# First stage of a hybrid encoder step: the sum of squares of the next block's inputs as two fp32r products, after unit 10

### Which function is being tuned?

```python
def rms_norm(x, g):
    xf = x.astype(jnp.float32)
    y = xf * lax.rsqrt(jnp.mean(xf * xf, axis=-1, keepdims=True) + EPS)
    return (y * g.astype(jnp.float32)).astype(x.dtype)

def project_mix_inputs(h, g_mix, w_in, q_gain, k_gain):
    u = rms_norm(h, g_mix)
    z = u @ w_in                      # 1024 -> 2560 columns
    q, k, v, a, b = jnp.split(z, ...)
    q = rms_norm(q.reshape(shp), q_gain)
    k = rms_norm(k.reshape(shp), k_gain)
    v = v.reshape(shp)
    glu = a * jax.nn.sigmoid(b)
    return q, k, v, glu
```

### What does the change do?

The sum of the next block's squares, `ssum`, is split in a high part (`zsh[:, 0]`, by ScalarE after the root of r48, in unit 10's place) and a low part (`zsl`, by VectorE after the reciprocal of r48). `sum_x` multiplies both with ones in fp32r instead of `ssum` with ones in fp32. It stands behind unit 10 in every block (before: behind unit 9 in the first block, behind unit 8 in the others), so the root and the reciprocal of the norm stand in unit 11's place. `ones_r` is an fp32r copy of the ones, made once by ScalarE.

```diff
+        ones_r = sb("ones_r", [P, P], F32R)
...
         def summed_at(bi):
-            return 9 if bi == 0 else 8
+            return 10
...
+            nc.scalar.activation(ones_r[:, :], c["ones"][:, :], ACT.Copy).then_inc(sel_in, 1)
...
                     nc.scalar.activation(r48[:, :], ps_ss[0:48, 0:N], ACT.Sqrt, scale=1.0 / HD,
                                          bias=c["eps"][0:48, :]).then_inc(ss_sd, 1)
+                    if bi + 1 < NB:
+                        act.wait_ge(x_add, (KD - 1) * (bi + 1))
+                        nc.scalar.activation(zsh[:, 0, :], ssum[:, :], ACT.Copy).then_inc(parts_done, 1)
...
                     nc.vector.reciprocal(r48[:, :], r48[:, :]).then_inc(ss_r, 1)
+                    if bi + 1 < NB:
+                        dve.wait_ge(parts_done, 2 * bi + 2)
+                        nc.vector.tensor_tensor(zsl[:, :], ssum[:, :], zsh[:, 0, :].bitcast(F32), ALU.subtract).then_inc(parts_done, 1)
...
             def sum_x(bi):
-                pe.wait_ge(x_add, (KD - 1) * bi)
+                pe.wait_ge(sel_in, 6)
+                pe.wait_ge(parts_done, 1 + 2 * bi)
                 pe.wait_ge(rs_sd, bi)
-                nc.tensor.matmul(ps_rs[:, 0:N], c["ones"][:, :], ssum[:, :], start=True, stop=True).then_inc(rs_mm, 1)
+                nc.tensor.matmul(ps_rs[:, 0:N], ones_r[:, :], zsh[:, 0, :], start=True, stop=False)
+                nc.tensor.matmul(ps_rs[:, 0:N], ones_r[:, :], zsl[:, :], start=False, stop=True).then_inc(rs_mm, 1)
```

More of the change, by code:

```diff
@@ L254, in project @@
         vec_in, made, filled, shaped, sel_in = (sem(n) for n in ("vec_in", "made", "filled", "shaped", "sel_in"))
-        w_in, w_first, hi_first = c["w_in"], sem("w_first"), sem("hi_first")
+        w_in, w_first, parts_done = c["w_in"], sem("w_first"), sem("parts_done")
         FIRST, REST = slice(0, 2 * P), slice(2 * P, KD * P)
@@ L563, in _ @@
                     act.wait_ge(w_first, 16)
-                    nc.scalar.activation(w_hi[:, 0, 0:2, :], w_raw[0][:, 0:2, :], ACT.Copy).then_inc(hi_first, 1)
+                    nc.scalar.activation(w_hi[:, 0, 0:2, :], w_raw[0][:, 0:2, :], ACT.Copy).then_inc(parts_done, 1)
                 if k % 2 == 0:
@@ L625, in low @@
                 if i == 0:
-                    pool.wait_ge(hi_first, 1)
+                    pool.wait_ge(parts_done, 1)
                     pool.wait_ge(sq_first[1], KD // 2)
@@ L864, in first_units @@
                             if k == 0:
-                                pe.wait_ge(hi_first, 1)
+                                pe.wait_ge(parts_done, 1)
                             if k == 2:
```

### Where does the old version spend its time?

How to read it: one execution, slowest core, us unless ns; L and a number is a source line. 1 busy time by engine, 2 the same in 40 slices (tenths; PEclk the granted TensorE clock), 3 DMA queues, 4 the chain that set the end, 5 groups by cost and what they waited for, 6 DMA issues and landing times.

```text
span 2590.6 us, 39959 instructions
## 1 busy us (share of the span) xinstructions
PE 2570.5 (99%) x13924; PEld 2498.8 (96%) x13924; DVE 1842.5 (71%) x3385; ACT 1266.0 (49%) x2283; POOL 624.3 (24%) x701
## 2 busy tenths in 40 slices
PE   9999999999999999999999999999999999999999
PEld 8999999999999999999999999999999999999999
DVE  4555569988888888777756877889538765766557
ACT  5444368888864223443334443423446443443465
POOL 6222234121122233323323323333300011111000
PEclk9999999999999999999999999999999999999999
DMA  5667798888678998898988898899896566665676
GB/s 204 214 214 244 234 360 280 281 288 277 198 246 254 296 304 285 302 346 287 316 313 310 277 335 308 306 324 322 294 327 186 161 191 184 186 199 176 201 235 186
DMA packets 316884, 677.13 MB, mean 261 GB/s; under 512 B 37485, under 2 KB 174573, under 8 KB 316141
## 3 DMA queue, kind: packets, MB, share of 16 engines
q1 hardware_dynamic: 295324, 603.78, 70.3%
q0 software_dynamic: 21360, 70.80, 7.6%
HBM read 512.19 MB, written 164.29 MB: 261 GB/s over the span
## 4 chain that ended last, share of the span: by engine, by line
PE 86%; DVE 5%; DMA 4%; ACT 2%; issue 2%; SPq 1%; POOL 0%; DVEq 0%; ACTq 0%; POOLq 0%
PE psum L198 52%; PE psum L2575 25%; PE psum L1585 3%; PE psum L1560 2%; DMA x<-in_w_gu 1%; DVE y L3187 1%; PE psum L1547 1%; PE psum L1548 1%; DMA a_cr<-in_cache 1%; DVE wres L3140 1%; DVE ul L685 0%; DMA o_y<-c_top 0%; ACT wres L3008 0%; DMA a_room<-in_w_in 0%; DMA x<-in_w_down 0%
## 5 line engine op out<-in xcount | busy, mean ns | idle before, releaser
L198 PE MATMUL psum<-uh,wres 128*128 128x416 f32 x3936 | 1118.3, 355 | 6.8 <-DVE ul L3204 2.0
L198 PEld LDWEIGHTS psum<-uh,wres 128*128 128x128 f32 x3936 | 737.0, 188 | 20.4 <-issue 3.9
L198 PE MATMUL psum<-ul,wres 128*128 128x416 f32 x1968 | 688.0, 350 | 0.0
L3008 ACT ACTIVATE wres<-x 128x1024 fp32r<-128x1024 f32 (+2 forms) x234 | 268.6, 1148 | 637.3 <-PE psum L198 562.6
L198 PE MATMUL psum<-wres 128*128 128x416 f32 x2304 | 448.0, 352 | 1.7 <-DVE wres L3140 0.6
L198 PEld LDWEIGHTS psum<-wres 128*128 128x128 f32 x2304 | 430.2, 188 | 9.5 <-issue 2.6
L2575 PE MATMUL psum<-wres 128*128 128x416 f32 x2104 | 426.1, 351 | 0.7 <-DVE c_top L2494 0.5
L2575 PEld LDWEIGHTS psum<-wres 128*128 128x128 f32 x2104 | 393.4, 188 | 6.5 <-issue 1.5
L198 PEld LDWEIGHTS psum<-ul,wres 128*128 128x128 f32 x1968 | 370.4, 188 | 6.4 <-issue 1.4
L3187 DVE SCALAR_TENSOR_TENSOR y<-c_top,vec,y 128x416 f32<-128x416 f32 (+1 forms) x600 | 335.5, 627 | 0.8
L1741 ACT ACTIVATE wres<-c_top 128x512 fp32r<-128x512 f32 (+1 forms) x302 | 181.4, 602 | 131.8 <-PE psum L2575 49.3
(11 more groups left out here) (314 smaller groups left out, 3651.1 us busy)
## 6 DMA issues: line engine op xcount, KB each, us to landing
x<-in_w_gu SPq DMA_DIRECT2D x132, 512.0 KB, 5.2
wres<-w_gu_lo SPq DMA_DIRECT2D x88, 512.0 KB, 6.1
c_top<-w_gu_sums SPq DMA_DIRECT2D x136, 256.0 KB, 3.1
x<-in_w_down SPq DMA_DIRECT2D x48, 704.0 KB, 6.3
w_gu_sums<-c_top POOLq DMA_DIRECT2D x60, 512.0 KB, 5.8
w_gu_lo<-wres SPq DMA_DIRECT2D x44, 512.0 KB, 6.5
c_top<-in_w_gu POOLq DMA_DIRECT2D x88, 256.0 KB, 5.8
wres<-w_down_lo SPq DMA_DIRECT2D x32, 704.0 KB, 7.4
```

Of the source, the lines that this page charges most:

```text
L198: mm = nc.tensor.matmul(out, w[wp](kw), u[up](ku), start=first and n == 0 and j == 0, stop=last and n == len(kts) - 1 and j == 2)
L3008: nc.scalar.activation(whi[v % 2][:, 0:kts, :], raw[v % 2][:, 0:kts, :], ACT.Copy).then_inc(hi_done, 1)
```

### What were the times without the change?

| what | before |
|---|---|
| time, median of 3 (lowest to highest) | 2589.0 us (2588.7 to 2592.37) |
| span of the profiled execution | 2590.6 us |
| TensorE (PE) busy | 2570.5 us, 99% |
| VectorE (DVE) busy | 1842.5 us, 71% |
| ScalarE (ACT) busy | 1266.0 us, 49% |
| GpSimd (POOL) busy | 624.3 us, 24% |
| chain that ended last, share of PE | 86% |

### What was expected?

The prediction took TensorE to bound the first stage. Block losses of 0.85 + 1.15 + 1.75 + 1.75 made +5.5 us, nothing later giving it back: 2594.3 us, range 2589.5 to 2598.

### Faster or slower?

The kernel needs nearly the same time, 0.33% more.

| what | before | after |
|---|---|---|
| time, median (lowest to highest), 5 runs each on one chip | 2590.34 us (2588.7 to 2592.37) | 2598.6 us (2595.58 to 2605.23) |
| ratio after to before, 95% interval | | 1.0033 (1.0022 to 1.0044) |
| span of the profiled execution | 2590.6 us | 2596.3 us |
| PE busy | 2570.5 us | 2571.8 us |
| DVE busy | 1842.5 us | 1833.3 us |

The kernel became slower, by 8.3 us in the medians; the interval of the ratio is 5.7 to 11.4 us. Busy times say nothing about it: they moved by little, and VectorE's even fell. What tells is where TensorE starts the same piece of work. Units 9, 10 and 11 and the next block's unit 0 are each followed by four transposes (L837 before, L847 after), a mark that both traces have.

The account below looks back on a forecast made before the run.

Parts of the forecast that it names:

- The saving of 0.33 us per sum: TensorE, first stage, four times: one fp32 sum of 0.70 us becomes two fp32r products of 0.38 us, 1.3 us in all.
- 0.75 us of wait for the low part: After unit 10, second block: TensorE ready at 129.36, VectorE's low part at about 130.05 behind r48's reciprocal, 0.75 us idle.
- Later splits and later copy of v at the blocks' ends: Norm's reciprocal in unit 11's slot: splits end at 140.9, not 137.25; blocks three and four also wait for v's copy.
- The sum of 0.85 + 1.15 + 1.75 + 1.75 = 5.5 us: TensorE's losses in the first to fourth block, +5.5 us in all; the second's 1.15 has the saving counted.
- Nothing later: After the four blocks' losses, nothing later gives the +5.5 us back; no further loss was counted.
- TensorE stays the bound, nothing gives it back: After the first stage TensorE remains the bound, so the whole +5.5 us stays in the kernel's time.

### Why was the prediction wrong?

The forecast was slower, at 2594.3 us with a range to 2598.0; measured were 2598.6 us. The direction was right and the time just out of the range. The main cause of the outcome is the later place of the sum. It puts the 2.74 us reciprocal of the next block's norm into the stretch from unit 10 to the next block's unit 0, where VectorE had stood idle for only 1.0 us ahead of the splits (second block). With the fp32 sum moved behind unit 10 and nothing else changed, the kernel took 2597.97 us against 2592.27 of the kernel before beside it, a ratio of 1.0027 (1.0014 to 1.0039), against 1.0033 (1.0022 to 1.0044) for the whole change.

- **The saving of 0.33 us per sum: right.** The forecast was 0.38 us for two fp32r products instead of 0.70 for one in fp32 (0.32 by these figures). With the parts ready in time the trace shows 0.38. By the Trainium skill (FP8 and Floating Point Precision, TensorE Precision Notes) true fp32 takes four passes; 0.70 against 0.19 us for one fp32r product is 3.7, about in agreement.
- **0.75 us of wait for the low part: right, a little high.** It was 0.65 us, and from unit 9's to unit 10's transposes the change took 6.10 us instead of 4.99, 1.11 more, where 0.75 + 0.38 was forecast. (The two times that the forecast gives for it, 130.05 and 129.36, are 0.69 apart; its steps of 0.5, 0.6 and 0.7 from 129.72 lead to 130.12 and so to 0.76.) With the low part made ahead of r48's reciprocal it came down to 5.36, but the time stayed 1.0026 times the kernel before: the wait was real and not what mattered most.
- **Later splits and later copy of v at the blocks' ends: right in kind and size.** The splits started 5.75 us behind unit 10's transposes, before 2.60, and from unit 11's transposes to those of the next unit 0 the blocks took 0.49, 0.80, 1.24 and 1.23 us longer, the last two with the copy of v.
- **The sum of 0.85 + 1.15 + 1.75 + 1.75 = 5.5 us: right for what it holds.** For each of the four blocks it counts the wait, the saving and the end together; the trace gives 4.44 us from unit 9 to unit 10, 3.76 at the ends, less 4 x 0.70 for the sums taken out: 5.4 us. (Added to the 2589.0 us of the kernel before it makes 2594.5; the forecast says 2594.3.)
- **"Nothing later", the next block taken to run as before: the step that failed.** It did not run as before. With the 0.70 of the old sum taken off, the stretches from unit 0's to unit 9's transposes took 0.67, 0.0, 3.17 and 1.47 us more in blocks two to five: 5.3 us, as much as all that was counted. The 0.67 may be scatter, as a kernel with an unchanged first block shows 0.58 there. The rest is this: VectorE's late run delays a copy of v, its store, and the load behind that store in SyncE's queue (the next x, in the fifth block weights). A piece of the cache behind that load reaches ScalarE later, and the product with the selector waits for what ScalarE makes behind the piece: 1.59 us in the fourth block and 1.28 in the fifth. Behind the first of these waits the granted clock stood at 0.50 for some 3 us, which cost another 1.55 us. With the fp32 sum moved by a single unit, from 8 to 9, and no parts at all, the fourth block's stretch took 50.43 us instead of 46.78 (wait 2.17 us, and again 0.50 behind it), so this loss needs neither the wait at the sum nor the split in parts. With the norm's reciprocal put behind the splits the load of x was still issued 4.53 us behind the transposes (4.66 without that move, 2.65 in the kernel before), and the kernel took 2601.38 us: the loss belongs to VectorE's stretch as a whole. No kernel put the load of x ahead of the store of v, so that last link is read from the traces and not tested.
- **"TensorE stays the bound, nothing gives it back": in part wrong, on the other side.** The profiled executions are 11.0 us apart at the end of the first stage, 9.9 early in the attention (score product at 375.57 and 385.47), 7.9 at its last score product (723.29 and 731.18), 6.1 in the last stage (2477.86 and 2483.95) and 5.7 in their spans. Some of it shows as shorter waits of TensorE: 0.9 us at the start of the attention (without a named releaser), 0.5 us in it for a load of low parts (1.2 us before, 0.7 after), 0.8 us later for a low part by VectorE (1.2 and 0.4). Another 1.60 us is the clock, in the kernel before: behind two waits of 1.22 and 1.74 us its granted clock fell to 0.50 between 652 and 656 us, and from 651.58 to 656.43 it took 4.85 us for what took 3.25 after (661.05 to 664.30).

```profile
653.00:654.00 1.00, 1.00 (x5) 0.71 (x4) 0.65 (x1) 0.00 (x0) 0.00 (x0) 0.50 1.10 386
```

That fall is no gain of the change: it stands in four of the seven profiled executions (before, both kernels with the sum at unit 9, and the one with the reciprocal behind the splits). So of the 11.0 us in the first stage about 1.55 are clock, and of the 5.3 us that come back 1.60. One trace of each kernel doesn't say how much of either is in every execution, and that the two nearly cancel here is luck. The terms that the trace shows in the first stage, 5.4 + 5.3 = 10.7 us, are over the 8.3 measured in the medians: the forecast missed a cost and a return, and they partly offset each other.

### What carries over to other kernels?

When an operation moves to a later place, add up each in-order engine over the whole stretch up to its next slack, and follow its end one step further, to the loads and stores queued behind it: here 2.7 us on an engine that was 71% busy cost the next blocks 5.3 us, 1.55 of them by the clock, against 4 x 0.65 = 2.6 us for the wait at the sum. Count what is gained on the bound engine (here 1.3 us of 2590) against that before choosing the place. Compare two traces by the start of the same piece of work, segment by segment; the busy shares did not move. Where a segment is longer and no wait stands in it, look at the granted clock of that stretch: the mean of the whole execution was 0.999 in both kernels and hid it.

### What did the runs show that was not expected?

- TensorE can fall to a granted clock of 0.50 for about 3 us behind an idle stretch of 1.6 us in an otherwise full stage, and need not: 2.76 us of idle in the fifth block of the kernel with the fp32 sum at unit 9 left it at 1.00. The traces don't show what decides it.
- The schedule had a slack of well under a microsecond in one place: the fourth block's load of x was issued 2.65 us behind the transposes after unit 0, in all six other kernels 4.5 to 4.7 us, and the block's middle then took 1.6 to 3.7 us more (the sum's own change taken off). The 1.6 is the one kernel in which the granted clock stayed at 1.00 there; in the five others about 1.5 us are the clock. The distance from that issue to ScalarE's use of the piece queued behind it hardly moved: 14.7 us before, 14.4 to 15.2 in the others.
- The kernel after scatters more than the kernel before: 2595.58 to 2605.23 us against 2588.7 to 2592.37 in five runs each. The runs don't show why.
